# One expert pass with branches inside each unit in place of four passes, one per token class, and separate waits on high and low weights

## The edit

The 42 units are written once for the loop and once for the last expert. In each unit `If` blocks on the class skip what the class doesn't need. The matmuls of a unit are put in another order: all high products of tile 0, then (by class) its low-activation products, then tile 1, and last the products with low weights of tile 0; the unit begins when the high weights are there and waits for the low ones only ahead of the products that read them. The number and shapes of the matmuls of a class stay. On ScalarE and VectorE tile 1 is now handled before tile 0. A second register, `whole`, holds 1 for classes 1 and 3, and a fifth row of a small table is computed for it once.

```diff
@@ table of classes
-            over_f = sb("over_f", [P, 4, N_EXP], F32, moe)
-            cls_i = sb("cls_i", [P, N_EXP], I32, moe)
+            cls_i = sb("cls_i", [P, 2 * N_EXP], I32, moe)
...
-        def by_class(eng, cls, body):
-
-            with eng.If(cls > 0):
-                with eng.If(cls > 1):
-                    with eng.If(cls > 2):
-                        body(3)
-                    with eng.Else():
-                        body(2)
-                with eng.Else():
-                    body(1)
-            with eng.Else():
-                body(0)
...
+        def whole_of(eng, e):
+            return eng.value_load(cls_i[0:1, bass.ds(e + N_EXP, 1)], min_val=0, max_val=1)
@@ ScalarE, step
+                if u < 4 * EC and q == 1:
+                    with act.If(cls > 0):
+                        with act.If(cls > 1):
+                            gate_ready()
+                            act.activation(e_a[:, 0, :], ps[:, 0, :], ACT.Silu)
+                            with act.If(cls > 2):
+                                act.activation(e_a[:, 1, :], ps[:, 1, :], ACT.Silu).then_inc(S["e_silu"], 2)
+                            with act.Else():
+                                act.copy(e_raw[:], ps[:, 1, :]).then_inc(S["e_silu"], 1)
+                        with act.Else():
+                            gate_ready()
+                            act.activation(e_a[:, 0, :], ps[:, 0, :], ACT.Silu).then_inc(S["e_silu"], 2)
+                    with act.Else():
+                        gate_ready()
+                        act.copy(e_raw[:], ps[:, 0, :]).then_inc(S["e_silu"], 1)
...
+                if u < 4 * EC and q == 2:
+                    with act.If(whole < 1):
+                        with act.If(cls > 1):
+                            act.wait_ge(S["e_tr"], 2 * EC * j + (2 * c + 1))
+                            act.activation(e_a[:, 1, :], ps[:, 6, :], ACT.Silu).then_inc(S["e_silu"], 1)
...
@@ VectorE, step
                 if u < 4 * EC and q == 3:
+                    with dve.If(cls > 1):
+                        dve.wait_ge(pe_half, gm(j, u + 1))
+                        dve.wait_ge(S["e_silu"], 2 * EC * j + (2 * c + 2))
+                        dve.tensor_tensor(e_a[:, 1, :], ps[:, 3, :], e_a[:, 1, :], ALU.mult)
                     dve.wait_ge(pe_half, gm(j, u + 1))
                     dve.wait_ge(S["e_silu"], 2 * EC * j + (2 * c + 2))
-                    for t in tiles_of(cls):
-                        ins = dve.tensor_tensor(e_a[:, t, :], ps[:, 2 + t, :], e_a[:, t, :], ALU.mult)
-                    ins.then_inc(S["e_ufree"], 1)
+                    dve.tensor_tensor(e_a[:, 0, :], ps[:, 2, :], e_a[:, 0, :], ALU.mult).then_inc(S["e_ufree"], 1)
...
@@ TensorE
-            def products(dst, a_hi, a_lo, b_hi, b_lo, start, stop, own_low):
-
-                pe.matmul(dst, a_hi, b_hi, start=start, stop=False)
-                if not own_low:
-                    pe.matmul(dst, a_lo, b_hi, start=False, stop=False)
-                return pe.matmul(dst, a_hi, b_lo, start=False, stop=stop)
+            def products(g, cls, cells):
+
+
+                pe.wait_ge(hi_done, g + 1)
+                for dst, a_hi, _, b_hi, _, first, _ in cells(0):
+                    pe.matmul(dst, a_hi, b_hi, start=first, stop=False)
+                with pe.If(cls > 0):
+                    for dst, _, a_lo, b_hi, _, _, _ in cells(0):
+                        pe.matmul(dst, a_lo, b_hi, start=False, stop=False)
+                    with pe.If(cls > 1):
+                        for dst, a_hi, _, b_hi, _, first, _ in cells(1):
+                            pe.matmul(dst, a_hi, b_hi, start=first, stop=False)
+                        with pe.If(cls > 2):
+                            for dst, _, a_lo, b_hi, _, _, _ in cells(1):
+                                pe.matmul(dst, a_lo, b_hi, start=False, stop=False)
+                        pe.wait_ge(lo_done, g + 1)
+                        for dst, a_hi, _, _, b_lo, _, final in cells(1):
+                            pe.matmul(dst, a_hi, b_lo, start=False, stop=final)
+                pe.wait_ge(lo_done, g + 1)
+                for dst, a_hi, _, _, b_lo, _, final in cells(0):
+                    last = pe.matmul(dst, a_hi, b_lo, start=False, stop=final)
+                last.then_inc(pe_half, 1)
...
-                    pe.wait_ge(lo_done, g + 1)
...
             def expert(j, last):
-                cls = class_of(pe, j)
-
-                def body(cls):
-                    for u in range(JOB):
-                        unit(j, u, cls)
...
-                by_class(pe, cls, body)
+                cls, whole = class_of(pe, j), whole_of(pe, j)
+                for u in range(JOB):
+                    unit(j, u, cls)
...
```

More of the change, by code:

```diff
@@ L242, in trunk @@
                 sel = sb("sel", [P, T, N_EXP], F32, tmp)
+                over_f = sb("over_f", [P, 5, N_EXP], F32, tmp)
                 h_all = sb("h_all", [P, T, D], F32, tmp)
@@ L714, in gathered, with step, gate_ready @@
                          ps[:, 2 + r % 2, :].rearrange("p (k s) -> p k s", k=2)).then_inc(S["ga_ev"], 1)
-            def step(j, u, cls, last):
+            def step(j, u, cls, whole, last):
                 c, q = u // 4, u % 4
-                up_to = folded(cls)
-                if u < 4 * EC and q == 1:
+                def gate_ready():
                     act.wait_ge(pe_half, gm(j, u + 1))
@@ L731, in step @@
                 if u == JOB - 1:
+                    with act.If(cls > 1):
+                        act.wait_ge(pe_half, gm(j, JOB))
+                        for h in range(2):
+                            act.copy(y_hi[1][:, h * C:(h + 1) * C], ps[:, Y_BANK[1][h], :])
                     act.wait_ge(pe_half, gm(j, JOB))
[L733 to L736, removed]
+                    for h in range(2):
+                        act.copy(y_hi[0][:, h * C:(h + 1) * C], ps[:, Y_BANK[0][h], :]).then_inc(S["y_hi_s"], 1)
@@ L737, in step @@
                 if not last or u + RING < JOB:
                     hi(gm(j, u + RING), (G_MOE + u + RING) % RAW, 16 * (JOB // RAW) * j + 16 * ((G_MOE + u + RING) // RAW + 1))
-                if u < 4 * EC and q == 2 and up_to is not None:
-                    act.wait_ge(S["e_tr"], 2 * EC * j + (2 * c + 1))
-                    act.activation(e_a[:, up_to, :], ps[:, 6, :], ACT.Silu).then_inc(S["e_silu"], 1)
+                if u < 4 * EC and q == 2:
+                    with act.If(whole < 1):
+                        with act.If(cls > 1):
+                            act.wait_ge(S["e_tr"], 2 * EC * j + (2 * c + 1))
+                            act.activation(e_a[:, 1, :], ps[:, 6, :], ACT.Silu).then_inc(S["e_silu"], 1)
+                        with act.Else():
+                            act.wait_ge(S["e_tr"], 2 * EC * j + (2 * c + 1))
+                            act.activation(e_a[:, 0, :], ps[:, 6, :], ACT.Silu).then_inc(S["e_silu"], 1)
@@ L742, in step @@
                 if u % 4 == 1 and 4 < u <= 4 * EC + 1:
+                    b0 = 0 if c == EC else 4
+                    with act.If(cls > 1):
+                        act.wait_ge(S["e_tr"], 2 * EC * j + 2 * c)
+                        act.copy(ea_hi[:, 4 * c - 4:4 * c, P:SEQ], ps[:, b0 + 1, :].rearrange("p (k s) -> p k s", k=4))
                     act.wait_ge(S["e_tr"], 2 * EC * j + 2 * c)
[L744 to L747, removed]
@@ L748, in step @@
-                    ins.then_inc(S["e_hi"], 1)
+                    act.copy(ea_hi[:, 4 * c - 4:4 * c, 0:P],
+                             ps[:, b0, :].rearrange("p (k s) -> p k s", k=4)).then_inc(S["e_hi"], 1)
                 if u == 8:
@@ L759, in expert @@
             def expert(j, last):
-                cls = class_of(act, j)
-                def body(cls):
-                    for u in range(JOB):
-                        step(j, u, cls, last)
-                by_class(act, cls, body)
+                cls, whole = class_of(act, j), whole_of(act, j)
+                for u in range(JOB):
+                    step(j, u, cls, whole, last)
             each_expert(act, expert)
@@ L1117, in _ @@
             link(dve.tensor_tensor(over_f[:, 3, :], over_f[:, 0, :], over_f[:, 1, :], ALU.add))
-            dve.tensor_tensor(over_f[:, 3, :], over_f[:, 3, :], over_f[:, 2, :], ALU.add)
+            dve.tensor_tensor(over_f[:, 4, :], over_f[:, 0, :], over_f[:, 1, :], ALU.subtract)
+            link(dve.tensor_tensor(over_f[:, 3, :], over_f[:, 3, :], over_f[:, 2, :], ALU.add))
+            dve.tensor_tensor(over_f[:, 4, :], over_f[:, 4, :], over_f[:, 2, :], ALU.add)
             dve.tensor_scalar(over_f[:, 0, :], over_f[:, 0, :], -4.0 * SEQ, float(H), ALU.mult, ALU.add)
             link(dve.tensor_tensor(over_f[:, 1, :], over_f[:, 1, :], over_f[:, 2, :], ALU.subtract))
-            dve.tensor_copy(cls_i[:], over_f[:, 3, :])
+            dve.tensor_copy(cls_i[:], over_f[:, 3:5, :].rearrange("p n e -> p (n e)"))
```

(115 more changed lines are left out.)

## The computation

```python
def moe_swiglu(h, w_router, w_gate, w_up, w_down):          # h: (1, 256, 1024) float32
    t = h.reshape(256, 1024)
    top_vals, top_idx = lax.top_k(t @ w_router, 2)
    gates = jax.nn.softmax(top_vals, axis=-1)
    combine = jnp.sum(one_hot(top_idx, 8) * gates[..., None], axis=1)
    out = jnp.zeros_like(t)
    for e in range(8):                                       # w_gate, w_up: (8, 1024, 3584), w_down: (8, 3584, 1024)
        out = out + combine[:, e:e + 1] * swiglu(t, w_gate[e], w_up[e], w_down[e])
    return out
```

## Where the time went without the edit

| | |
|---|---|
| time, median of 3 (lowest, highest) | 1746.75 us (1744.51, 1749.02) |
| profiled execution: its own time / span | 1743.84 / 1742.0 us |
| mean granted TensorE clock | 0.958 |
| busy: TensorE, VectorE, ScalarE | 1599.1 (92%), 1179.6 (68%), 1036.6 us (60%) |
| matmuls | 7183 |
| memory queue | 423.86 MB, 67.8% of 16 engines' span |
| instruction queues q8, q14 | 75 and 47 packets, 1.23 and 0.39 MB |
| chain that ended last | TensorE 68%, issue 11%, VectorE 9%, ScalarE 7%, DMA 4% |

### Profiler output for the unedited kernel

The page is one execution under the profiler, slowest core; times in us unless marked ns, Lnnn a source line. Parts: engine busy times, 40 slices in busy tenths (PEclk is TensorE's granted clock), DMA queues, the critical chain, the costliest instruction groups (busy, mean ns, idle before and its releaser), DMA issues.

```text
span 1742.0 us, 20204 instructions
## 1 busy us (share of the span) xinstructions
PE 1599.1 (92%) x7183; PEld 1260.9 (72%) x7184; DVE 1179.6 (68%) x969; ACT 1036.6 (60%) x958; POOL 29.1 (2%) x35
## 2 busy tenths in 40 slices
PE   8989999999798989998979999969999699998896
PEld 6767888877576678776758888858888577767664
DVE  4534545458976978877975555445554499999797
ACT  5455543348347876776864444434454478888685
POOL 0000000006000000000000000000000000000000
PEclk9968999999889999999989999989999899999899
DMA  9501555534056998997994555536555499999995
GB/s 339 188 31 49 193 192 171 186 115 160 1 206 220 387 397 299 361 322 284 389 386 151 203 202 199 198 130 202 194 198 205 155 344 396 390 390 403 324 390 221
DMA packets 184400, 425.47 MB, mean 244 GB/s; under 512 B 8196, under 2 KB 11444, under 8 KB 184278
## 3 DMA queue, kind: packets, MB, share of 16 engines
q1 hardware_dynamic: 184278, 423.86, 67.8%
HBM read 422.77 MB, written 1.06 MB: 243 GB/s over the span
## 4 chain that ended last, share of the span: by engine, by line
PE 68%; issue 11%; DVE 9%; ACT 7%; DMA 4%; DVEq 1%; SPq 0%; ACTq 0%
PE ps L1598 16%; PE ps L1601 15%; PE ps L1600 7%; PE ps L1245 6%; PE ps L1243 6%; PE ps L1244 6%; DVE wlo L785 6%; ACT whi L500 4%; DMA raw<-in_od_exp_gate_dram 2%; PE ps L1658 2%; PE ps L1285 1%; DVE cv L1018 1%; DMA raw<-in_od_exp_down_dram 1%; PE ps L1678 1%; PE ps L1679 1%
## 5 line engine op out<-in xcount | busy, mean ns | idle before, releaser
L785 DVE TENSOR_TENSOR wlo<-raw,whi 128x2048 fp32r<-128x2048 f32 x399 | 909.5, 2291 | 451.4 <-ACT whi L500 447.0
L500 ACT CAST whi<-raw 128x2048 fp32r<-128x2048 f32 x399 | 762.7, 1913 | 466.3 <-PE ps L1601 295.4
L1598 PE MATMUL ps<-whi,g_hi 128*128 128x512 f32 x1120 | 481.7, 430 | 83.4 <-issue 58.7
L1601 PE MATMUL ps<-wlo,g_hi 128*128 128x512 f32 x1120 | 449.5, 401 | 0.0
L1598 PEld LDWEIGHTS ps<-whi,g_hi 128*128 128x128 f32 x1120 | 215.3, 192 | 159.8 <-issue 69.3
L1601 PEld LDWEIGHTS ps<-wlo,g_hi 128*128 128x128 f32 x1120 | 215.0, 192 | 58.7 <-issue 11.5
L1598 PE MATMUL ps<-whi,ea_hi 128*128 128x512 f32 x560 | 224.8, 401 | 5.8 <-ACT e_a L741 3.5
L1601 PE MATMUL ps<-wlo,ea_hi 128*128 128x512 f32 x560 | 221.1, 395 | 0.0
L1600 PE MATMUL ps<-whi,g_lo 128*128 128x512 f32 x336 | 134.9, 401 | 0.0
L1598 PEld LDWEIGHTS ps<-whi,ea_hi 128*128 128x128 f32 x560 | 105.2, 188 | 38.9 <-DVE wlo L785 10.0
L1601 PEld LDWEIGHTS ps<-wlo,ea_hi 128*128 128x128 f32 x560 | 105.3, 188 | 22.5
(11 more groups left out here) (287 smaller groups left out, 1782.1 us busy)
## 6 DMA issues: line engine op xcount, KB each, us to landing
raw<-in_od_exp_gate_dram SPq DMA_DIRECT2D x112, 1024.0 KB, 6.3
raw<-in_od_exp_up_dram SPq DMA_DIRECT2D x112, 1024.0 KB, 6.2
raw<-in_od_exp_down_dram SPq DMA_DIRECT2D x112, 1024.0 KB, 7.8
raw<-in_ev_w_in_dram SPq DMA_DIRECT2D x12, 1024.0 KB, 11.4
raw<-in_ev_ffn_gate_dram SPq DMA_DIRECT2D x11, 1024.0 KB, 5.0
raw<-in_ev_ffn_up_dram SPq DMA_DIRECT2D x11, 1024.0 KB, 5.0
raw<-in_ev_ffn_down_dram SPq DMA_DIRECT2D x11, 1024.0 KB, 4.8
raw<-in_od_w_in_dram SPq DMA_DIRECT2D x10, 1024.0 KB, 5.1
```

What stands on the lines that cost most here:

```text
L500: act.copy(whi[:, r, :], raw[:, s, :]).then_inc(hi_done, 1)
L785: dve.tensor_tensor(wlo[:, r, :], raw[:, s, :], whi[:, r, :].bitcast(F32), ALU.subtract).then_inc(lo_done, 1)
L1598: pe.matmul(dst, a_hi, b_hi, start=start, stop=False)
L1601: return pe.matmul(dst, a_hi, b_lo, start=False, stop=stop)
```

## A guess before measuring

Memory was taken to set the pace with one token tile, TensorE with two. Seams -45, early start -5 and branches +10 gave -40 us from the kernel before, so 1706 us, 8 in 10 between 1668 and 1756.

## Timing with the edit

Slower: a run takes 4.0% more time than it did.

The changed kernel takes 1817.71 us (median of 4, 1812.35 to 1820.81) against 1746.25 us before (median of 4): a ratio of 1.0404, 95% interval 1.0375 to 1.0433. It is 4% slower, outside the range predicted and on the other side. Its profiled execution has a span of 1819.0 us.

What follows compares the result with a forecast made beforehand.

Steps and rivals of the forecast that it cites:

- the far jump at each seam between experts: At expert seams, engines jump to another class's copy of 42 units; without that, a seam takes 5 us instead of 13.4.
- one-tile stages get half of that: Six one-tile experts keep half of 9 us each, 27 us, as VectorE has 5 us of slack in 100.
- the early start on high weights: Units starting once high weights are there shortens latency, not the rate: 5 us gained.
- branches on ScalarE and VectorE: In one-tile experts, 15 to 20 branches each at an estimated 0.1 us: 6 experts lose 10 us.
- the loop's own jump: The jump that stays at each expert seam after the change, with the seam put at 5 us.
- the slow matmuls behind a gap: On TensorE after a seam, matmuls last 0.79 and 0.63 us instead of 0.40; 1 us comes back.
- The rival that was named: Each taken branch empties TensorE's queue: 84 two-tile units, four branches of 0.3 us, 100 us; about 1800 us; slower 0.21.

## Review

### Why the prediction was wrong

The prediction was 1706 us, 40 us faster, on these steps: the far jump at each seam between experts is removed; one-tile stages get half of that; the early start on high weights gives 5 us; branches on ScalarE and VectorE cost 10 us. The kernel took 1817.71 us, 71 us slower. That is a gain of some 62 us (the kernel without the loads against the one before) and a loss of 133 us.

**The main cause.** The `If` blocks on ScalarE brought table loads with them. In the trace of the changed kernel the first rounding behind each block with a Silu in one of its branches has an `ACT_TABLE_LOAD` of 1283 ns ahead of it, and so has each Silu that comes after such a rounding; copies behind a block without a Silu have none. We read this as the build not knowing, behind such a block, which table is loaded; the traces show where the loads stand and not why. None of them is needed in the pass: one load of Silu's table ahead of it serves roundings and Silus alike. The expert pass went from 14 of these loads to 182, and the 168 more are 215.5 us of ScalarE's time. With the table loaded once ahead of the experts, and every branch kept, the kernel took 1684.51 us, 133 us less. With 175 such loads added by hand to the kernel before in place of its 14, and no branch, it took 1883.9 us, 137 us more. The two runs agree, from both sides. (The Trainium skill, "ScalarE: Activation LUTs", section "What ACT_TABLE_LOAD costs", gives the load itself 1283 ns, and the trace agrees. For a switch to another set it adds a drain of 1380 ns. In this trace the rounding that follows a load at 1605.18 us starts at 1606.47 us, 1.29 us later, so no drain is seen there. Nor is one seen at a certain switch ahead of the experts, in the kernel before: a square root at 138.58 us, 0.30 us long, the load at 138.90 us, an exponential at 140.19 us.)

**The step that failed.** The prediction priced the branches at 0.1 us each on ScalarE and VectorE, 10 us in all, and took the operations of ScalarE to stay the same. It counted branch instructions and not what is put around a branch; the loads that came with them cost 133 us. The price fell on the one-tile stages: there ScalarE was busy 86.46 of 100 us, and three loads for each four gate and up units are 21 in an expert, 26.9 us of ScalarE in an expert of 105 to 129 us. That makes, as an estimate, 0.86 x 110.5 + 26.9 = 122 us of work for the sixth expert, which took 110.5 us before; it took 140.9 us. So its work no longer fits in the time. The other 19 us are not work of ScalarE: TensorE stood 3.55 us for a late Silu in a chunk, 103 us in 31 such waits of the whole kernel, where it was 17.7 us in 24 before and 21.6 us in 25 with one load. The granted clock went with it: 0.93 in a one-tile stretch of 100 us, where it was 1.00 before. A folded one-tile expert grew by 15 to 30 us, 112 us for five of them, net of what they gained at the seams. Two-tile experts, where ScalarE is about half idle, took 28 loads each (35.9 us), in the changed kernel and in the kernel before with loads added; in the latter they grew by 0.5 us at most.

**The seams: the gain was there, larger than forecast, and the account of the stop was wrong in part.** The prediction put 45 us on them. TensorE's gap of 13.37 us between the two two-tile experts is gone after the change, and those experts went from 237.6 and 231.1 to 221.6 and 216.7 us. With the table loads out of the way, putting the four copies, the old order of matmuls and the single wait back on TensorE alone cost 65.3 us, and 60.3 us against the kernel that had the single wait already. The two-tile experts made up 31 us of the 65.3 (18 predicted) and the one-tile ones 32 us (27 predicted).

The prediction read the stop as a jump to another class's copy, 13.4 us at every seam. But the two experts around the stop of 13.37 us are both of class 2, so they run the same copy, and between two experts of class 0 TensorE stopped 0.20 us. The stops at the other seams were 5.8 to 13.5 us. They come with the four copies on TensorE, since they returned with them, 59.7 us in seven stops; which jump in that code costs the time isn't shown. For the one-tile experts the prediction let half of a gain of 9 us through, because VectorE and memory were nearly full. The stops in their stretches were 33.5 us in all, and with one load these stretches became 29 us shorter, so most of it came through. That 27 lies so near is luck: stops set too long, and a share set too small.

The prediction left 5 us of stop at a seam for the loop's own jump; in the changed kernel the seam between the two-tile experts has none, and the stops that are left are 1.08 us and, in the last expert's own code, 4.77 us. It also allowed too little for the slow matmuls behind a gap: the profile shows matmuls of 0.79 and 0.63 us there where 0.40 is usual, and a granted clock of 0.81 over the 11 us from 1149 us on. A two-tile expert gained 14 to 16 us, more than the gap itself. (The Trainium skill, "Runtime: NRT & Kernel Launch", section "Instruction fetch mechanics", says that a taken branch to a target outside the two pages at hand must first fetch the page. That TensorE stops for up to 13.5 us with the copies of the pass in the program, and not at all in the two-tile experts with branches over a few matmuls, agrees with it. So do the queues that carry instructions: 11 packets, 0.12 MB, in the 14 us around the stop of 13.37 us, and none in 20 us around the stop of 0.20 us. No run here shows which page was waited for.)

**The rival that was named missed as well.** The strongest way to the slower side was that each taken branch empties TensorE's queue, 100 us in the two-tile stages. There TensorE is busy 100.00 of 100 us after the change, with 465 matmuls against 466. The kernel did come out slower, but not in this way. The short branches on TensorE cost nothing that shows.

**The early start on high weights** was given 5 us. Without it the kernel with one load took 1689.52 us against 1684.51 us, 5.0 us more. The match is partly luck: in the profiled executions 3.75 us of the difference were there before the first expert product, where the early start plays no part. The branches of ScalarE and VectorE were given 10 us: with the single pass on these two engines only, and no table loads in the pass, the kernel took 1.0015 (1.0003 to 1.0026) times the kernel before, 2.6 us more, and that balance also holds 14 table loads fewer than before, 18 us of ScalarE's time. A cost of about 10 us isn't ruled out by it, since some of those 18 us may have come back; their price alone wasn't measured.

### What to carry to other kernels

When control flow is added on ScalarE, count its operations in the program that was built and not in the source: each block with a table function in one of its branches can bring table loads, and loading the table once by hand ahead of the loop takes them out (here every other change of function in the program then needed a load by hand too). Ask of an added cost what the engine does in each stage: 28 loads cost 0.5 us where ScalarE was half idle, and 21 cost 25 us where it was nearly full. Branches over a few matmuls inside a unit were cheaper here than four copies of the whole pass, with which TensorE stopped up to 13.5 us between experts, and 13.4 us even between two of the same class.

### What the runs showed that was not expected

A plain rounding copy gets a table load behind a block with a Silu in it, though it needs none: 112 of the 182 loads stand ahead of such copies, and with the table of Silu loaded once they ran without. The Silu that follows then gets a load of its own. And the gain of the single pass came with TensorE: with four copies on TensorE and one on the other two engines the kernel took 1749.79 us, with one copy on all three 1684.51 us.
